# VectorE looks up expert slots, GpSimd only gathers, and the dots are spread over the stages of a pick

## The edit

The lookup moves from GpSimd to VectorE, at the end of each pick: an equality, a multiply and one reduction for each half. GpSimd's program in an expert layer holds only the gathers. Each pick keeps 14 dots, now at all ten stages of it (2, 1, 1, 2, 1, 2, 1, 1, 2, 1) instead of 4, 4, 4, 2 at the first four; 13 dots instead of 5 follow the picks, and 59 instead of 55 lie in the scatter blocks. The candidate list of a head has 112 sums instead of 256: of the 16 x 16 pairs, rows 0 to 3 in full and 4 columns of the other 12 rows. The slots of tile 1 are transposed behind u block 80, those of tile 2 behind block 100, and the first one-hot matrices need those of tile 1 alone. The weights of tile 1 are made inside the third pick, those of tile 2 among the 13 dots.

```diff
+FULL_A, PART_B = 4, 4
+NCAND = FULL_A * TK + (TK - FULL_A) * PART_B
-DOTS_A_PICK = 14
-EXP_AFTER = [12, 40, 78]
-SL_AFTER = [56, 82]
+DOTS_A_STAGE = [2, 1, 1, 2, 1, 2, 1, 1, 2, 1]
+DOTS_A_PICK = sum(DOTS_A_STAGE)
+EXP_AFTER = [12, 42, 76]
+SL_AFTER = [80, 100]
-LONE_DOTS = 5
+LONE_DOTS = 13
+DOTS_TO_WEIGH = 6
+def slots_of(layer, n):
+    return 1 if n < RP[layer][1] // GRP else 2
 def dots_at(b):
-    return 2 if (b - SCATTER_FROM) % 4 == 1 else 1
+    return 2 if (b - SCATTER_FROM) % 3 == 1 else 1
...
# GpSimd
-        def find_slots(layer, i, hh):
...
-            for n in range(GRING):
-                gather(layer, n)
-            find_slots(layer, 0, 1)
...
+            for n in range(2 * SLOTS):
+                if n == SLOTS // 2:
+                    g.wait_ge(idx_ready, 2 * layer + 2)
                 gather(layer, n)
# ScalarE
         def hot_b(layer, n):
+            moved(act, ("sl", layer, slots_of(layer, n)))
...
-                if b == SL_AFTER[1]:
-                    for i in (1, 2):
-                        moved(act, ("sl", layer, i))
-                    act.wait_ge(slots_found, 2 * NT * (layer + 1))
+                if b == SL_AFTER[0]:
                     for n in range(HOTS):
                         hot_b(layer, n)
# VectorE, pick
+            steps.add(v.tensor_tensor(full, V16[0:nr, 0:8:2, 0:FULL_A].unsqueeze(3).to_broadcast([nr, 4, FULL_A, TK]),
+                                      V16[0:nr, 1:8:2, :].unsqueeze(2).to_broadcast([nr, 4, FULL_A, TK]), ALU.add))
+            steps.add(v.tensor_tensor(part, V16[0:nr, 0:8:2, FULL_A:TK].unsqueeze(3).to_broadcast([nr, 4, TK - FULL_A, PART_B]),
+                                      V16[0:nr, 1:8:2, 0:PART_B].unsqueeze(2).to_broadcast([nr, 4, TK - FULL_A, PART_B]), ALU.add))
...
+            for half, pair in enumerate((JAF, JBF)):
+                steps.wait()
+                steps.add(v.tensor_tensor(eq, pair[0:nr, :].unsqueeze(2).to_broadcast([nr, 64, TK]), iota, ALU.is_equal))
+                steps.wait()
+                steps.add(v.tensor_tensor(eq4, eq4, I16F[0:nr, n % 2, half:8:2, :].unsqueeze(2).to_broadcast([nr, 4, TK, TK]), ALU.mult))
+                steps.wait()
+                ins = v.tensor_reduce(out=SLN[i][0:nr, half, hh * 64:hh * 64 + 64], in_=eq, axis=AXX, op=ALU.add)
+                if half == 0:
+                    steps.add(ins)
+                else:
+                    ins.then_inc(slots_found, 1)
# VectorE, picks and experts
                 def between():
                     if p == 0:
                         late()
-                    for _ in range(min(4, left[0])):
+                    if p == 2 and stage[0] == 5:
+                        weigh(layer, 1)
+                    for _ in range(DOTS_A_STAGE[stage[0]]):
                         dot(layer, sent[0])
                         sent[0] += 1
-                        left[0] -= 1
+                    stage[0] += 1
...
-                if p % 2 == 0:
-                    weigh(layer, p // 2)
-            weigh(layer, NT - 1)
+                if p == 0:
+                    weigh(layer, 0)
         def make_eq(layer, n):
+            moved(v, ("sl", layer, slots_of(layer, n)))
...
-            for _ in range(LONE_DOTS):
+            for n in range(LONE_DOTS):
+                if n == DOTS_TO_WEIGH:
+                    weigh(layer, NT - 1)
                 dot(layer, sent)
                 sent += 1
```

More of the change, by code:

```diff
@@ L311, in trunk @@
     JBF = place("pair_b_f", [TT, 64], cell=c)
-    SLN = place("slots", [TT, NT, 3, SLOTS], cell=c)
+    SLN = [place(f"slots{i}", [TT, 3, SLOTS], cell=c) for i in range(NT - 1)]
     assert c[0] <= RING0
-    CAND = place("cand", [TT, 4, TK * TK], cell=[LNG_AT])
+    CAND = place("cand", [TT, 4, NCAND], cell=[LNG_AT])
     c = [Z0]
@@ L321, in trunk @@
     GS = place("g_sum", [TT, PH], cell=c)
+    SLN.append(place("slots2", [TT, 3, SLOTS], cell=c))
+    JSF = place("pair_row_start", [TT, 64], cell=c)
     HOT0 = c[0]
@@ L326, in trunk @@
     cmax = max(cmax, c[0])
-    EQ = place("hit", [TT, 2, 64, TK], cell=[HOT0])
+    EQ = place("hit", [TT, 64, TK], cell=[LNG_AT + 4 * 4 * NCAND])
+    assert 4 * (4 * NCAND + 64 * TK) <= 2 * 4 * D
     YT = place("y_t", [128, C, TD], cell=[HOT0])
@@ L398, in trunk @@
     v_rows_used = sem("v_rows_used")
-    pairs_ready, slots_found, sc_ready, exp_ready, g_ready = (
-        sem(x) for x in ("pairs_ready", "slots_found", "sc_ready", "exp_ready", "g_ready"))
+    slots_found, sc_ready, exp_ready, g_ready = (
+        sem(x) for x in ("slots_found", "sc_ready", "exp_ready", "g_ready"))
     act_weighed = sem("act_weighed")
@@ L531, in all_experts @@
                 if use == NORM_LOAD:
-                    sp.wait_ge(pairs_ready, 2 * NT * (layer + 1))
+                    sp.wait_ge(slots_found, 2 * NT * (layer + 1))
                     load_ln(2 * layer + 1, a["ln_ffn_g"][layer], a["ln_ffn_b"][layer])
@@ L659, in experts @@
         def experts(layer):
-            find_slots(layer, 0, 0)
             g.wait_ge(idx_ready, 2 * layer + 1)
             computed(g, ("q12", layer, 7))
-            for n in range(GRING):
-                gather(layer, n)
-            find_slots(layer, 0, 1)
[L666 to L677, removed]
+            for n in range(2 * SLOTS):
+                if n == SLOTS // 2:
+                    g.wait_ge(idx_ready, 2 * layer + 2)
                 gather(layer, n)
@@ L840, in slots_transposed @@
             pe.wait_ge(g_ready, layer * NT + i + 1)
-            transposes(("sl", layer, i), [(128, k * RP[layer][i], SLN[0:RP[layer][i], i, k, :]) for k in range(3)])
+            transposes(("sl", layer, i), [(128, k * RP[layer][i], SLN[i][0:RP[layer][i], k, :]) for k in range(3)])
         def u_part(layer):
@@ L1187, in experts @@
                     act.wait_ge(sc_ready, layer * NT + i + 1)
-                    g = G0[:, :] if i == 0 else SLN[0:RP[layer][i], i, 2, :]
+                    g = G0[:, :] if i == 0 else SLN[i][0:RP[layer][i], 2, :]
                     act.activation(g, g, ACT.Exp).then_inc(exp_ready, 1)
@@ L1466, in pick @@
             top16(lambda r: SCR[i][0:nr, rows0 + r, :], lambda r, e: V16[0:nr, r, 8 * e:8 * e + 8], lambda r, e: I16[0:nr, r, 8 * e:8 * e + 8], 8)
-            cand = CAND[0:nr, :, :].rearrange("p h (a b) -> p h a b", a=TK)
+            full = CAND[0:nr, :, 0:FULL_A * TK].rearrange("p h (a b) -> p h a b", b=TK)
+            part = CAND[0:nr, :, FULL_A * TK:NCAND].rearrange("p h (a b) -> p h a b", b=PART_B)
             steps.wait()
[L1469 to L1472, removed]
+            steps.add(v.tensor_tensor(full, V16[0:nr, 0:8:2, 0:FULL_A].unsqueeze(3).to_broadcast([nr, 4, FULL_A, TK]),
+                                      V16[0:nr, 1:8:2, :].unsqueeze(2).to_broadcast([nr, 4, FULL_A, TK]), ALU.add))
+            steps.add(v.tensor_tensor(part, V16[0:nr, 0:8:2, FULL_A:TK].unsqueeze(3).to_broadcast([nr, 4, TK - FULL_A, PART_B]),
+                                      V16[0:nr, 1:8:2, 0:PART_B].unsqueeze(2).to_broadcast([nr, 4, TK - FULL_A, PART_B]), ALU.add))
             steps.add(v.tensor_copy(I16F[0:nr, n % 2, :, :], I16[0:nr, :, :]))
@@ L1478, in pick @@
             steps.add(v.tensor_scalar(JA[0:nr, :], J[0:nr, :], 4, None, ALU.logical_shift_right))
-            steps.add(v.tensor_scalar(JB[0:nr, :], J[0:nr, :], 15, None, ALU.bitwise_and))
-            g = G0[:, :] if i == 0 else SLN[0:nr, i, 2, :]
+            steps.add(v.tensor_scalar(JB[0:nr, :], J[0:nr, :], 2, None, ALU.logical_shift_right))
+            g = G0[:, :] if i == 0 else SLN[i][0:nr, 2, :]
             ins = v.tensor_tensor(g[:, hh * 64:hh * 64 + 64].rearrange("p (h k) -> p h k", h=4), SC[0:nr, :, :],
@@ L1487, in pick @@
             steps.wait()
[L1488 to L1491, removed]
+            steps.add(v.scalar_tensor_tensor(out=JAF[0:nr, :], in0=JB[0:nr, :], scalar=float(FULL_A * (TK - PART_B) // PART_B), in1=JA[0:nr, :],
+                                             op0=ALU.subtract, op1=ALU.max))
             steps.wait()
-            iota = IOTA16[0:nr, :].unsqueeze(1).to_broadcast([nr, 64, TK])
-            steps.add(v.tensor_tensor(EQ[0:nr, 0, :, :], JAF[0:nr, :].unsqueeze(2).to_broadcast([nr, 64, TK]), iota, ALU.is_equal))
-            v.tensor_tensor(EQ[0:nr, 1, :, :], JBF[0:nr, :].unsqueeze(2).to_broadcast([nr, 64, TK]), iota, ALU.is_equal).then_inc(pairs_ready, 1)
+            steps.add(v.tensor_scalar(JSF[0:nr, :], JAF[0:nr, :], float(PART_B), float(FULL_A * (TK - PART_B)), ALU.mult, ALU.add))
+            steps.wait()
+            steps.add(v.scalar_tensor_tensor(out=JSF[0:nr, :], in0=JAF[0:nr, :], scalar=float(TK), in1=JSF[0:nr, :], op0=ALU.mult, op1=ALU.min))
+            steps.wait()
+            steps.add(v.tensor_tensor(JBF[0:nr, :], J[0:nr, :], JSF[0:nr, :], ALU.subtract))
+            iota = IOTA16[0:nr, :].unsqueeze(1).to_broadcast([nr, 64, TK])
+            eq = EQ[0:nr, :, :]
+            eq4 = eq.rearrange("p (h k) a -> p h k a", h=4)
```

(34 more changed lines are left out.)

## The computation

```python
q = (xb @ w_q).reshape(PEER_CHUNK, PEER_HEADS, D_KEY)
s1 = einsum('thc,hkc->thk', q[..., :D_HALF], keys1)      # 128 keys
s2 = einsum('thc,hkc->thk', q[..., D_HALF:], keys2)      # 128 keys
v1, i1 = top_k(s1, 16)
v2, i2 = top_k(s2, 16)
cand = (v1[..., :, None] + v2[..., None, :]).reshape(PEER_CHUNK, PEER_HEADS, 256)
cand_idx = (i1[..., :, None] * N_KEYS + i2[..., None, :]).reshape(PEER_CHUNK, PEER_HEADS, 256)
sc, j = top_k(cand, 16)
idx = take_along_axis(cand_idx, j, axis=-1)
g = softmax(sc, axis=-1)
act = gelu(einsum('thkd,td->thk', u[idx], xb))
w = g * act
out = einsum('thk,thkd->td', w, v[idx])
```

## The kernel as it stood

| | before |
|---|---|
| median of 3 runs | 2235.1 us |
| profiled execution | 2237.82 us, span 2235.8 us |
| TensorE busy | 2101.1 us (94%) |
| VectorE busy | 1286.9 us (58%) |
| GpSimd busy | 766.0 us (34%) |
| ScalarE busy | 514.3 us (23%) |
| dots of gathered rows (L1522) x256 | 326.1 us busy, 182.9 us idle before them |
| adds of gathered rows (L1530) x256 | 328.9 us busy, 296.6 us idle before them |
| GpSimd's multiply for the lookup (L641) x24 | 59.4 us busy |
| GpSimd's partial sums for the lookup (L644) x72 | 91.9 us busy |

### One profiled run, no edit

How to read it: one execution, slowest core, us unless ns; L and a number is a source line. 1 busy time by engine, 2 the same in 40 slices (tenths; PEclk the granted TensorE clock), 3 DMA queues, 4 the chain that set the end, 5 groups by cost and what they waited for, 6 DMA issues and landing times. The chain is left out here.

```text
span 2235.8 us, 30856 instructions
## 1 busy us (share of the span) xinstructions
PE 2101.1 (94%) x11955; PEld 1898.7 (85%) x11955; DVE 1286.9 (58%) x2867; ACT 514.3 (23%) x1489; POOL 766.0 (34%) x712
## 2 busy tenths in 40 slices
PE   7899999799999999997998999999689999999993
PEld 5559999799999999996445547999689999999993
DVE  1636477758995555554104334667776996455457
ACT  1501111029980000000002210211116992000000
POOL 2001455543434334330013100254555644333332
PEclk9999999899999999998998989999899999999996
DMA  6150688688889999994245342098777999999995
GB/s 217 63 185 1 242 317 317 255 304 305 304 308 395 409 409 408 407 404 163 75 156 186 113 151 85 4 382 331 281 275 266 345 329 375 408 409 409 409 408 191
DMA packets 180386, 615.05 MB, mean 275 GB/s; under 512 B 19860, under 2 KB 21908, under 8 KB 179984
## 3 DMA queue, kind: packets, MB, share of 16 engines
q1 hardware_dynamic: 101392, 327.75, 38.8%
q0 software_dynamic: 78848, 285.31, 33.9%
HBM read 608.77 MB, written 4.22 MB: 274 GB/s over the span
## 5 line engine op out<-in xcount | busy, mean ns | idle before, releaser
L850 PE MATMUL bank<-x_transposed,expert_rows 128*128 128x208 f32 (+1 forms) x4096 | 714.4, 334 | 0.0
L879 PE MATMUL bank<-act,expert_rows 128*128 128x208 f32 (+1 forms) x4096 | 693.7, 333 | 3.1 <-DVE act L1578 2.8
L850 PEld LDWEIGHTS bank<-x_transposed,expert_rows 128*128 128x128 f32 x4096 | 695.8, 191 | 0.4 <-issue 0.2
L879 PEld LDWEIGHTS bank<-act,expert_rows 128*128 128x128 f32 x4096 | 692.8, 190 | 3.7 <-DVE act L1578 3.1
L1530 DVE SCALAR_TENSOR_TENSOR x_nat<-gathered_rows,gather_w,x_nat 128x1024 f32<-128x1024 f32 x256 | 328.9, 1285 | 296.6 <-DMA gathered_rows<-peer_v,gather_idx 295.6
L656 POOL DMA_INDIRECT gathered_rows<-peer_u,gather_idx x256 | 305.6, 1194 | 374.9 <-DVE u_dot_x L1522 279.7
L1522 DVE CUSTOM_DVE_ANT_0 gathered_rows<-gathered_rows,x_nat 128x1024 f32<-128x1024 f32 x256 | 326.1, 1290 | 182.9 <-DMA gathered_rows<-peer_u,gather_idx 182.6
L656 POOL DMA_INDIRECT gathered_rows<-peer_v,gather_idx x256 | 244.0, 953 | 390.2 <-DVE x_nat L1530 366.0
L641 POOL TENSOR_TENSOR hit<-hit,top_idx_f 128x1024 f32<-128x1024 f32 (+2 forms) x24 | 59.4, 2476 | 433.3 <-DVE hit L1495 433.3
L1147 ACT ACTIVATE hot_b<-hot_b,slots_t 128x128 f32<-128x128 f32 x400 | 164.8, 482 | 3.3
L1058 ACT ACTIVATE ln_std<-ln_mean_var 128x1 f32<-128x1 f32 (+2 forms) x12 | 2.4, 204 | 707.3 <-DVE ln_mean_var L1318 707.3
(11 more groups left out here) (245 smaller groups left out, 1488.0 us busy)
## 6 DMA issues: line engine op xcount, KB each, us to landing
expert_rows<-peer_u_t SPq DMA_DIRECT2D x256, 512.0 KB, 6.2
expert_rows<-peer_v SPq DMA_DIRECT2D x256, 512.0 KB, 8.4
peer_w_q<-peer_w_q SPq DMA_DIRECT2D x8, 2048.0 KB, 17.4
fox_w_in<-fox_w_in SPq DMA_DIRECT2D x6, 2048.0 KB, 8.1
rg_w_in<-rg_w_in SPq DMA_DIRECT2D x4, 2048.0 KB, 17.4
rg_w_out<-rg_w_out SPq DMA_DIRECT2D x1, 4096.0 KB, 12.8
gathered_rows<-peer_u,gather_idx POOLq DMA_INDIRECT x256, 8.0
gathered_rows<-peer_v,gather_idx POOLq DMA_INDIRECT x256, 11.2
```

The lines of the kernel that those rows point to most:

```text
L850: last = pe.matmul(ps(name, 128, 0, TDS[layer]), lhsT=EXP[slot][:, c * 128:c * 128 + 128], rhs=XT[:, c, N0:N0 + TDS[layer]], start=c == 0, ...
L879: last = pe.matmul(ps(name, 128, 0, TDS[layer]), lhsT=EXP[slot][:, c * 128:c * 128 + 128], rhs=ACTS[:, b, 0:TDS[layer]], start=b == 0, sto ...
```

## A guess before measuring

TensorE, busy for 94% of the span, was taken to bound the kernel. From 2235 us, 42 for the stops and 13 for the tail came off and 2 for scatter blocks went on: 2181 us, range 2166 to 2203.

## On the chip

Change in run time: -3.3%.

The changed kernel takes 2164.48 us (median of 4 runs, 2164.23 to 2165.07) against 2236.3 us for the kernel before beside it: a ratio of 0.9674, 95% interval 0.9658 to 0.9691, or 72 us less. The predicted time was 2181 us with a range of 2166 to 2203.

A forecast was written before the change was run, and what follows sets the result against it.

The forecast's parts named there:

- both long stops: TensorE's stops before tile 1's slot transposes at block 56, 15.39 us in layer 0 and 26.94 in layer 1, should go.
- why they go: Slots are asked for at block 80, 211 us after block 0, so even picks at the old pace are in time.
- the picks: With GpSimd free of lookups and keeping gathered rows coming, a pick should shrink from 58 us to some 42.
- the sum: Whole kernel: 2235 - 42 - 13 + 2, near 2181 us.
- the stops' worth: Losing TensorE's two long stops at tile 1's slot transposes, one in each layer, should gain 42.3 us.
- the tail: End of layer 1: adds start some 31 us earlier against TensorE and end with it; about 13 us go.
- the price in the scatter blocks: Four more dots there bring VectorE, busy 142.19 of 149 us, to its limit and may cost 0 to 3 us a layer.
- The rival: Picks stay at 58 us plus lookup, TensorE stops again, tail gain lost: about 2240 us; no separate chance given.

## Review

### Why the prediction was right on the side and missed in size

**The main cause.** The time fell by 72 us, from 2236.3 to 2164.5, at two places. The first is TensorE's stops in front of the slot transposes. They are gone because the weights of tile 1 are ready at 370.1 and 1547.6 us instead of 421.6 and 1627.3; the u blocks took 18.5 and 32.9 us less, with the slow clock behind the stops. For this it is enough to lay VectorE's dots of gathered rows at all ten stages of a pick: that alone, in the kernel before, gave 2180.9 us, 53 us less, and u blocks as short as in the changed kernel (409.0 and 378.7 us against 408.7 and 378.3). It is not the only way. With the dots bunched again at the first four stages of a pick, the changed kernel still had these weights, which it makes inside the third pick, before u block 56 ended (388.8 and 1578.4 us against 406.6 and 1582.3), and took 2180.3 us, 15.8 more than with the dots spread, most of it by a stop of 10.54 us at the first one-hot products of layer 1. The second place is the tail, from TensorE's last v product to the end of the span. It is 20.8 us shorter because no dots were left for after the u blocks: with twelve left over again the changed kernel took 2184.5 us, 20.0 more, all of it in the tail. Two other parts were worth little: the lookup put back on GpSimd, with the dots spread, cost 9.7 us (2174.2), and the transposes put back behind blocks 56 and 82 cost nothing (2164.6).

**Right: what bounds the kernel, and that both long stops would go.** The prediction took TensorE's 15.39 and 26.94 us stops as the thing to gain, and 81 u blocks now run without one. TensorE's stretch of v blocks in layer 1 keeps its length, 333.6 us.

**Wrong: why they go.** The prediction said that the slots are asked for at block 80 instead of 56, and that even slow picks are then in time. With the transposes back at 56 and 82 no stop returned and the time was the same. The weights of tile 1 had come earlier, by faster picks and by their place inside the third pick. Even with the dots bunched and picks of 48 to 51 us they came before block 56 ended, so no kernel that was run needed the later place. Whether it would have been enough with picks at the old pace was not measured.

**Right in size, half right in reason: the picks.** They were to shrink from 58 to some 42 us since GpSimd, free of lookups, would keep the rows coming. They did shrink, from 55 to 59 us to 40 to 46 (one took 56, with 14 us of waiting for ScalarE's exponential). But with the dots spread alone, and the lookup still on GpSimd, they already took 45 to 47 us; with the lookup on VectorE and short candidate lists, but the dots bunched, 48 to 51. The spread, which the prediction gave no part in this, saves some 11 us a pick by itself, the lookup's move with the short lists some 7, and both together some 14. VectorE's wait for rows in the picks of layer 0 (246 to 480 us) was 78.0 us before and 34.1 after; in the changed kernel bunched dots alone raise it to 61.9, and the lookup on GpSimd alone to 68.2. A bunch of 14 dots at the head of a pick used up the 5 buffers and then asked for none: GpSimd sat idle 13.08 us before its lookup of the third pick, against 2.00 us with the dots spread. The 78 us that VectorE sat idle for rows had named the gathers as the wait; they did not say what held the gathers back, and the prediction put all of it on the lookup.

**Too small: the sum.** It took 42 + 13 - 2 = 53 us off. The runs show 51.5 + 20.8 - 0 = 72.3. The three terms follow.

**Too small: the stops' worth.** The sum took 42.3 us, the two long stops alone. The u blocks gave 51.5. A third stop of 1.85 us in layer 1, in front of the transposes of tile 2, was left out, and so was what a stop does to the clock: TensorE started again at a granted clock of 0.86 over the next 19 us in layer 0, 0.89 in layer 1 and 0.76 over 7 us behind the third stop, 6.4 us in all.

**Too small: the tail.** It was to lose 13 us, the adds ending with TensorE. They ended 6.4 us before it, where they had ended 13.6 us after it, and the layer norm of tile 0 was then done before TensorE's last product. The first add came 3.4 us after the first v block instead of 31.1, which is 27.7 us; 20.0 of that arrived at the last add, since the last adds before the change ran faster:

```profile
2192.16 8.23 DVE L1530 SCALAR_TENSOR_TENSOR x_nat<-gathered_rows,gather_w,x_nat 128x1024 f32<-128x1024 f32 x6 [0.47 <-DMA gathered_rows<-peer_v,gather_idx]
```

These six took 8.23 us, where a row took 2.56 us earlier. All DMA engines together moved 409 GB/s from 2150 to 2170 us and 249 from 2192 to 2200; that the rows came faster because TensorE's loads had ended is likely by this, but no run shows it by itself.

**Wrong: the price in the scatter blocks.** Four more dots there were to cost 0 to 3 us a layer, VectorE being 142 of 149 us busy. They cost nothing: the u blocks of layer 1 took 378.26 us with 59 dots and 378.27 with 55. The stage table of the changed kernel in these blocks shows VectorE fuller still (104.32 of 108 us), and TensorE without 1.47 us alone, its stop before the first v block, which was 1.37 us before:

```profile
1704.00:1812.00 108.00, 106.53 (x736) 106.08 (x735) 104.32 (x208) 94.35 (x305) 66.32 (x40) 1.00 0.93 340
```

**The rival.** Picks that stay at 58 us and take the lookup on top were to bring 2240 us. No run had such picks. In the nearest, the changed kernel with bunched dots, they took 48 to 51 us and the kernel 2180.3. What the short candidate lists add by themselves was not measured; with the lookup on GpSimd and the dots spread, picks took 44 to 47 us with short lists and 45 to 47 with full ones, so there the lists did not set the pace.

### What to carry to other kernels

Where one engine fetches into a small ring for another, the user's own order decides whether the fetcher can work: use the buffers at an even pace through the whole phase, not in a bunch at its head, and look at what the fetcher waited for before blaming its other work alone. A leftover of a chain that must follow a phase (here 12 dots before the adds) is paid at the end of the program when that chain ends last, 20 us here; put it inside the phase while its engine still has idle time there. Count a stop of TensorE with the slower matmuls behind it, here 6.4 us behind 44.2 us of stops. When a change has several parts, put each back alone and also run one alone: two parts can each be enough, and then taking back either shows little.

### What the hardware showed beside it

The granted clock of 0.86 behind the stop of 15.39 us is not a mean of many small cuts but one low stretch and then full speed. In the kernel before, right after that stop:

```profile
421.70:426.00 4.30, 4.30 (x14) 4.20 (x15) 4.30 (x13) 0.77 (x2) 4.22 (x2) 0.50 0.00 0
426.00:430.00 4.00, 4.00 (x22) 3.97 (x21) 4.00 (x21) 0.34 (x1) 3.84 (x4) 0.86 0.30 102
430.00:434.00 4.00, 4.00 (x24) 4.00 (x24) 2.53 (x2) 0.69 (x2) 3.84 (x3) 1.00 0.48 160
```

0.50 is the lower of its two levels, 1.2 GHz, and 14 matmuls fit where full speed holds some 26. The Trainium skill, "TensorE: Matmul & The Clock Gate", Part 1, says that the array's clock is either halved or full and that idleness brings the half; this trace agrees, with 0.50 and then 1.00.

VectorE and GpSimd slowed each other down. The product that makes the weights of tile 1 took 2.10 us before, while GpSimd's first lookup multiply ran (419.10 to 421.44), and 0.29 us in the changed kernel, where GpSimd was idle at that time:

```profile
419.49 2.10 DVE L1508 TENSOR_TENSOR slots<-slots,g_sum 128x128 f32<-128x128 f32 x1
```

It ended 0.15 us after GpSimd's multiply. A dot that began at 429.73, beside GpSimd's second multiply, took 2.80 us where 1.22 is usual. GpSimd's three partial sums took 7.25 us beside VectorE's work and 3.38 us with VectorE mostly idle, while the four dots that ran beside the sums of 7.25 us kept their 1.22 us, so it is not always VectorE that pays. The Trainium skill, "GPSIMD Engine Reference", says in section 1, Specifications, that GpSimd shares its SBUF interfaces with VectorE and names instructions with two SBUF inputs among those that contend; these rows agree, and give the price.
